# One-hot matrices of the expert weights built for eight tokens per VectorE operation

## The diff under test

VectorE builds two groups (eight tokens) at once, in every even turn of its loop. `ohi` is made by a comparison of eight tokens and a multiplication by the gates over the same eight tokens in place; `ohj` by one comparison of eight tokens between the two. VectorE now waits once per pair for `oh_used`, and TensorE for a semaphore of each matrix, which rise once per pair.

```diff
             for i in range(BUILT):
                 c = i % 4
-                pe.wait_ge(oh_ready, i + 1)
+                pe.wait_ge(ohj_ready, i // 2 + 1)
+                pe.wait_ge(oh_ready, i // 2 + 1)
                 pe.wait_ge(g_taken, i + 1)
...
             for j in range(BUILT):
-                c, i = j % 4, j + SKIP
-                dve.wait_ge(oh_used, j + 1 + 8)
-                v.tensor_tensor(ohj[:, 4 * c:4 * c + 4, :], iotan[:, :].unsqueeze(1).broadcast_to([P, 4, NK]),
-                                lists[:, 1, 4 * i:4 * i + 4].unsqueeze(2).broadcast_to([P, 4, NK]), ALU.is_equal)
-                if j == 0:
-                    freed(dve, N_LIST)
-                    freed(dve, N_LIST + 2)
-                for t in range(4):
-                    tok = 4 * i + t
-                    mm = v.tensor_scalar(ohi[:, 4 * c + t, :], iotan[:, :], lists[:, 0, tok:tok + 1],
-                                         lists[:, 2, tok:tok + 1], ALU.is_equal, ALU.mult)
-                mm.then_inc(oh_ready, 1)
+                if j % 2 == 0:
+                    c, tok = j % 4, 4 * (j + SKIP)
+                    eight = lambda t: t[:, 4 * c:4 * c + 8, :]
+                    listed = lambda q: lists[:, q, tok:tok + 8].unsqueeze(2).broadcast_to([P, 8, NK])
+                    places = iotan[:, :].unsqueeze(1).broadcast_to([P, 8, NK])
+                    if j == 0:
+                        freed(dve, N_LIST)
+                        freed(dve, N_LIST + 2)
+                    dve.wait_ge(oh_used, j + 2 + 8)
+                    step(v.tensor_tensor(eight(ohi), places, listed(0), ALU.is_equal))
+                    v.tensor_tensor(eight(ohj), places, listed(1), ALU.is_equal).then_inc(ohj_ready, 1)
+                    settled()
+                    v.tensor_tensor(eight(ohi), eight(ohi), listed(2), ALU.mult).then_inc(oh_ready, 1)
                 for n in range(GAP, EARLY):
                     if rest_after(n) == j:
                         rest_early(n)
```

More of the change, by code:

```diff
@@ L320, in build @@
         xhi_ready, xlo_ready = sem("xhi_ready"), sem("xlo_ready")
-        oh_ready, oh_used, g_taken = sem("oh_ready"), sem("oh_used"), sem("g_taken")
+        ohj_ready, oh_ready, oh_used, g_taken = sem("ohj_ready"), sem("oh_ready"), sem("oh_used"), sem("g_taken")
         piece_out = [sem(f"piece_out{k}") for k in range(PRING)]
```

## The computation

```python
vals, idx = lax.top_k(sc, PEER_TOPK)                  # per head: 16 of 128 keys, for each of two halves
...
best, pos = lax.top_k(cand, PEER_TOPK)                # per head: 16 of the 256 pairs (i, j)
g = jax.nn.softmax(best, axis=-1)
...
act = jax.nn.gelu(jnp.einsum("td,tkd->tk", xt, ue)) * gt
return jnp.einsum("tk,tkd->td", act, ve)
```

## Where the time went without the edit

| | us |
|---|---|
| time, median of 3 runs (lowest to highest) | 1630.06 (1626.07 to 1630.55) |
| time of the profiled execution | 1628.63 |
| its span | 1626.8 |
| TensorE matmul busy | 1587.6 (98%) |
| VectorE busy | 1382.7 (85%) |
| first to last L1761 start | 539.2 to 710.3 |
| first to last L912 matmul start | 543.4 to 713.0 |

### Profiler output for the unedited kernel

One profiled execution on the slowest core, in us unless ns is written; L12 is line 12 of the kernel. 1 busy time (PEld: TensorE's weight loads), 2 busy tenths in 40 slices (PEclk: granted clock), 3 DMA queues, 4 the chain that ended last, 5 costly groups with the idle time before them and its releaser, 6 DMA issues.

```text
span 1626.8 us, 23629 instructions
## 1 busy us (share of the span) xinstructions
PE 1587.6 (98%) x7941; PEld 1313.7 (81%) x7941; DVE 1382.7 (85%) x2751; ACT 643.2 (40%) x950; POOL 565.3 (35%) x479
## 2 busy tenths in 40 slices
PE   6999999999999999999999999999999999999997
PEld 4887764675556899988889888898988898888886
DVE  6788867765999999978989898989988888988886
ACT  3334654241112666663333333333333333333333
POOL 0000000011555300015555455554545566656510
PEclk7999999989999999999999999999999999999999
DMA  9522215532212255589999999999999999999981
GB/s 370 188 106 78 78 53 204 221 144 70 90 67 85 99 207 190 206 286 367 375 370 359 368 365 369 364 369 363 358 344 353 344 350 361 344 348 346 362 292 61
DMA packets 144460, 417.89 MB, mean 257 GB/s; under 512 B 11520, under 2 KB 56576, under 8 KB 138624
## 3 DMA queue, kind: packets, MB, share of 16 engines
q1 hardware_dynamic: 96128, 247.01, 42.2%
q0 software_dynamic: 47104, 167.83, 27.2%
q10 hardware_dynamic: 1152, 2.10, 0.3%
HBM read 389.59 MB, written 27.26 MB: 256 GB/s over the span
## 4 chain that ended last, share of the span: by engine, by line
PE 81%; DVE 12%; DMA 3%; issue 2%; ACT 1%; SPq 0%; DVEq 0%; ACTq 0%
PE ps L924 30%; PE ps L854 26%; PE ps L636 10%; PE ps L627 6%; PE ps L912 3%; PE ps L781 3%; DMA big<-pv 1%; DVE low L1768 1%; DVE att L1636 1%; DMA big<-wada 1%; DVE att L1647 1%; DVE big L1634 1%; DVE big L1652 1%; DVE low L1613 1%; DVE low L1761 1%
## 5 line engine op out<-in xcount | busy, mean ns | idle before, releaser
L924 PE MATMUL ps<-Vs,As 128*128 128x512 f32 x2286 | 538.6, 391 | 2.5 <-DVE As L1800 2.5
L924 PEld LDWEIGHTS ps<-Vs,As 128*128 128x128 f32 x2286 | 427.5, 188 | 87.7 <-DVE As L1800 2.8
L854 PE MATMUL ps<-xs,Us 128*128 128x352 f32 x2832 | 472.6, 322 | 2.3 <-DVE Us L1780 1.7
L854 PEld LDWEIGHTS ps<-xs,Us 128*128 128x128 f32 x2832 | 453.9, 188 | 16.1 <-DVE Us L1755 3.9
L565 POOL DMA_INDIRECT big<-pv,islot x160 | 235.0, 1468 | 163.4 <-DVE low L1839 77.7
L1279 ACT ACTIVATE att<-ps 128x384 f32<-128x384 f32 x96 | 47.2, 492 | 398.5 <-PE ps L854 398.4
L1797 DVE TENSOR_TENSOR Vs<-big,Vs 128x1024 fp32r<-128x1024 f32 x127 | 155.2, 1222 | 37.3 <-ACT Vs L1285 37.3
L627 PE MATMUL ps<-big 128*128 128x512 f32 (+1 forms) x416 | 161.1, 546 | 0.0
L1839 DVE SCALAR_TENSOR_TENSOR low<-big,act_w,low 128x1024 f32<-128x1024 f32 x128 | 157.3, 1279 | 0.0
L1285 ACT ACTIVATE Vs<-big 128x1024 fp32r<-128x1024 f32 x127 | 134.1, 1056 | 57.4 <-PE ps L924 40.8
L627 PEld LDWEIGHTS ps<-big 128*128 128x128 f32 x416 | 78.7, 192 | 74.0 <-issue 57.1
(11 more groups left out here) (234 smaller groups left out, 2044.4 us busy)
## 6 DMA issues: line engine op xcount, KB each, us to landing
big<-puT SPq DMA_DIRECT2D x128, 512.0 KB, 5.9
big<-pv SPq DMA_DIRECT2D x64, 1024.0 KB, 11.4
big<-stream SPq DMA_DIRECT2D x31, 1024.0 KB, 4.9
gmat<-big SPq DMA_DIRECT2D x11, 2048.0 KB, 7.3
att<-gmat SPq DMA_DIRECT2D x31, 704.0 KB, 13.9
low<-wada SPq DMA_DIRECT2D x28, 512.0 KB, 5.0
work<-wada SPq DMA_DIRECT2D x12, 512.0 KB, 4.9
big<-wada SPq DMA_DIRECT2D x8, 512.0 KB, 13.4
```

What stands on the lines that cost most here:

```text
L854: mm = nc.tensor.matmul(ps[:, 6 + e, XTOK:DT], a, xs[:, b, k, XTOK:DT], start=(k == 0 and a is hi and b == 0), stop=(k == KT - 1 and a is lo))
L924: mm = nc.tensor.matmul(ps[:, 2 * b + half, :], a, v_parts[:, w, half * T:(half + 1) * T], start=(opens and a is hi and w == 0), stop=(las ...
```

## Timing with the edit

The kernel now needs 1.7% more time.

| | before | after |
|---|---|---|
| time, median of six runs each (lowest to highest), us | 1629.88 (1626.07 to 1630.55) | 1655.86 (1654.46 to 1661.79) |
| span of the profiled execution, us | 1626.8 | 1653.1 |
| first L854 of the 22 tiles to the first behind the last group, us | 545.21 to 713.21: 168.00 | 546.50 to 741.87: 195.37 |
| granted TensorE clock in the stage | 1.00 | 0.97 |

The change makes the kernel slower: ratio 1.0167, 95% interval 1.0150 to 1.0183, or 26.0 us between the medians. In the two profiled executions the stage of the groups is 195.37 - 168.00 = 27.4 us longer; what lies ahead of it took 1.3 us more and what lies behind it 2.4 us less. So the loss is in the stage.

The account below looks back on a forecast made before the run. The prediction took TensorE and VectorE as level at 7.65 us a round, and the coarser handover as the larger cost. Losses of 16.5, 2.2, about 2.5 and about 1 us gave +22 us: 1651 us, range 1640 to 1657.

Parts of the forecast that it names:

- TensorE and VectorE are level ahead of the change: Between about 539 and 714 us, both engines were said to need 7.65 us per four groups and one hidden tile.
- Three wide operations cost 3.40 us a pair: In VectorE's building of two groups, three operations of 1024 elements at 1.13 us each replace 3.26 us.
- In nine rounds a group stands behind a hidden tile and VectorE must wait for it: By the placement formula, 4 + 5 = 9 rounds between even groups, where VectorE waits 4.95 us from the tile's start.
- Those rounds cost 1.83 us each, 16.5 us: Rounds between even groups were to take 9.48 us instead of 7.65, nine times 1.83, in all 16.5 us.
- the 1 us that the sum had for semaphores: Semaphore latency in the stage of the groups was put at about 1 us in all.
- The 1.13: VectorE's time for the next hidden tile's low part, 1.13 us, counted in the 9.48 us round between even groups.
- Rounds between odd groups 2.2 us: Eight rounds between odd groups were each to take 7.93 us, 0.27 more than before, in all 2.2 us.
- changes of parity and the end 2.5: Where tiles change between even and odd groups, and at the stage's end, a loss of about 2.5 us.
- All of it is on the path: The whole +22 us was to lengthen the kernel, since the dense stage starts from the last group.
- forecast sum of 22: Total loss forecast for the stage of the groups: 16.5, 2.2, about 2.5 and about 1, together +22 us.
- The way to no loss that the prediction named: Wide operations within 3.26 us and VectorE's lead covering the coarser ring: 1630 us; chance within 0.3% 0.07, faster 0.03.

## Looking back

### Why the prediction was right in its mechanism and short in size

VectorE builds the gate matrices of a group of four tokens, TensorE multiplies them, and a ring of four groups lies between the two. At 22 places TensorE also does a hidden tile, 24 matmuls of 4.03 us together, behind a group; a round is the time from one hidden tile to the next. The change makes VectorE hand groups over two at a time, an even one and the odd one behind it.

The main cause of the outcome (1655.86 us against 1629.88, +26.0) is this handover by pairs in a ring that holds only two of them: where a hidden tile stands between the two groups of a pair, VectorE must wait out the tile before it may build the next pair, and TensorE then waits for that pair. The nine rounds in which this happens hold 22.5 of the 27.4 us that the stage of the groups lost in the trace. It was shown from two sides: with the ring doubled and nothing else changed, the changed kernel took 1639.08 us; with the old, narrow operations kept and only the handover made pairwise, the kernel took 1650.52 us. Point by point:

- **TensorE and VectorE are level ahead of the change, so either one's delay is the stage's.** Right. When VectorE's work for a round grew from 7.65 to 7.95 us, the rounds did too: with the hidden tiles moved behind odd groups so that no pair is split, the kernel took 1638.81 us, with rounds of 7.95.
- **Three wide operations cost 3.40 us a pair, 0.14 more than the eight narrow comparisons and two comparisons of four tokens.** Right: 3.41 us against 3.26. The comparison for `ohj` gained (1.136 us for eight tokens, 2 x 0.60 before), but for `ohi` the old operation compared and multiplied in one pass (8 x 0.257 = 2.06 us), and the new one needs two passes (2 x 1.136 = 2.27 us). The wide operations without the tight ring (the ring doubled) made the stage 7.5 us longer in the trace; the median of the whole kernel was 9.7 us above the kernel before. The Trainium skill ("VectorE: DVE Perf Modes", the section on the TRN2 errata) says that every VectorE operation that reads SBUF pays a fixed cost, so that few large ones beat many small ones. The trace agrees for the `ohj` half, and shows that a second pass over the data costs more than the merging saved for the other half. That section's formula for an fp32 tensor_tensor addition, (N + 151) / 0.96 ns, gives an estimate of 1.22 us for 1024 elements. The trace has 1.22 for the comparisons and the multiplication.
- **In nine rounds a group stands behind a hidden tile and VectorE must wait for it.** Right in count and in kind: VectorE waited nine times, 19.0 us, for the group behind the tile, and with the ring doubled not once.
- **Those rounds cost 1.83 us each, 16.5 us.** This step failed, in size. They cost 22.5 us. The round was forecast as 4.95 (tile and group behind it) + 3.40 (the next pair) + 1.13 (low part of the next tile's weights) = 9.48 us; undisturbed it is 9.69, because a handover between engines counts an operation to its end and not to the start of the next (3.50 us for the three), and because TensorE gets going about 0.1 us after that end. That is 2.04 a round, 18.4 us; the 1 us that the sum had for semaphores, without a row to go by, covers half of these 1.9. The 1.13 comes out by luck as much as by the reason given: in the trace the first group of the next pair, which takes 1.13 us too, stands beside the low part, and both end within 0.1 us of each other ahead of the tile. The other 4.1 us were not in the sum at all, since it left TensorE's clock at its full level without saying why: the gaps of 1.85 us that the waiting opens in TensorE's work made its clock fall from 2.4 to 1.2 GHz three times. With the gaps filled by matmuls on constants, all nine rounds took 9.67 to 9.70 us at a granted clock of 1.00 (1.00 is 2.4 GHz).
- **Rounds between odd groups 2.2 us, changes of parity and the end 2.5, semaphores 1.** A change of parity is a place where the tiles go over from even to odd groups or back. Together 5.7 forecast, the last two without working; measured 4.9 in the trace outside the nine rounds: six rounds at 0.29 to 0.31 more, the two that follow a change of parity 0.99 each, the rest 1.1.
- **All of it is on the path.** Right: the stage grew by 27.4 us, against a forecast sum of 22, and the two profiled spans differ by 26.3.

The way to no loss that the prediction named, a lead of VectorE that covers the coarser ring, did not come about: in each of these nine rounds the ring itself ended the lead.

### What to carry to other kernels

When a producer's unit is made larger and the ring stays as it is, count the ring in the new units: here four groups became two pairs, and whatever the consumer does between the two halves of a unit (a tile of 4.03 us) entered the producer's loop. Either give the ring more units or put the other work between units, not inside one; each of the two alone gave back about 17 of the 26 us here. And before merging small operations into a large one, see whether the small one did two steps in one pass; two wide passes against one narrow pass lost 0.21 us a pair here.

### What the runs showed of the hardware

TensorE's clock fell to 1.2 GHz after idle gaps of no more than 1.85 us between stretches of work of some 7.8 us, and not after each of them: in the changed kernel after three of the gaps, in the kernel with narrow operations and pairwise handover, whose gaps are 1.65 us, twice. Each fall cost 1.4 to 1.6 us. With the tiles moved, or the ring doubled, the gaps ahead of groups were at most 1.5 us and mostly under 0.4, and the clock of the stage stayed at 1.00. Matmuls on constants that left 0.28 us of each gap served to hold it up as well, in all nine rounds. The Trainium skill ("TensorE: Matmul & The Clock Gate", Part 1) describes such a gate, which goes by how busy the engine has been and knows two levels. The windows of the changed kernel agree, with 1.00 before a fall and 0.50 in it, values between them only in stretches that hold a change of level.
